# A hybrid decoder layer on one core: where the sixteen value bursts of the sample tokens stand

**Profile.** One profiled execution on the slowest core, in us unless ns is written; L12 is line 12 of the kernel. 1 busy time (PEld: TensorE's weight loads), 2 busy tenths in 40 slices (PEclk: granted clock), 3 DMA queues, 4 the chain that ended last, 5 costly groups with the idle time before them and its releaser, 6 DMA issues. The chain is left out here.

```text
span 1604.3 us, 20812 instructions
## 1 busy us (share of the span) xinstructions
PE 1494.0 (93%) x8219; PEld 1156.8 (72%) x8219; DVE 1100.0 (69%) x1688; ACT 499.0 (31%) x748; POOL 570.7 (36%) x412
## 2 busy tenths in 40 slices
PE   5887999989999998989998989999998899999998
PEld 2332378767888876436766555679998899999997
DVE  1615299999994798999776788856668665564222
ACT  2411422212211222131112444553345444453110
POOL 2000245444336865637034576213111445520000
PEclk8998999999999999999999999999999999999999
DMA  9996145323225887959347676232422232222222
GB/s 345 328 371 209 40 73 111 93 66 92 79 79 179 271 296 257 321 188 357 100 134 272 187 227 192 84 132 94 132 66 86 73 106 84 88 67 73 86 86 79
DMA packets 156275, 248.77 MB, mean 155 GB/s; under 512 B 11885, under 2 KB 104253, under 8 KB 155915
## 3 DMA queue, kind: packets, MB, share of 16 engines
q1 hardware_dynamic: 131086, 164.22, 31.6%
q0 software_dynamic: 23104, 76.16, 15.1%
q10 hardware_dynamic: 1989, 7.07, 1.1%
HBM read 237.58 MB, written 10.20 MB: 154 GB/s over the span
## 5 line engine op out<-in xcount | busy, mean ns | idle before, releaser
L2566 POOL TENSOR_TENSOR w_lo<-w_raw,w_hi 128x1024 fp32r<-128x1024 f32 x65 | 162.7, 2504 | 284.9 <-ACT w_hi L1252 284.8
L659 PE MATMUL ps<-bh,wqr 128*128 128x288 f32 x944 | 208.1, 297 | 7.3 <-DVE wqr L1766 6.6
L1252 ACT ACTIVATE w_hi<-w_raw 128x1024 fp32r<-128x1024 f32 x88 | 91.5, 1040 | 316.9 <-PE ps L610 255.4
L2626 POOL DMA_INDIRECT kv<-cache_k,idxT x128 | 141.7, 1107 | 81.2 <-DVE kprod L2274 48.4
L2626 POOL DMA_INDIRECT kv<-cache_v,idxT x128 | 127.5, 996 | 108.7 <-PE ps L1039 73.4
L659 PEld LDWEIGHTS ps<-bh,wqr 128*128 128x128 f32 x944 | 158.4, 190 | 8.0 <-DVE wqr L1766 6.8
L610 PE MATMUL ps<-h_hi,w_hi 128*128 128x512 f32 x352 | 139.0, 395 | 2.3 <-DVEq L2065 1.3
L610 PE MATMUL ps<-h_lo,w_hi 128*128 128x512 f32 x352 | 137.6, 391 | 0.0
L610 PE MATMUL ps<-h_hi,w_lo 128*128 128x512 f32 x352 | 137.5, 391 | 0.0
L675 PE MATMUL ps<-a_hi,wqr 128*128 128x288 f32 x704 | 121.6, 295 | 0.0
L1022 PE MATMUL ps<-h,wn 128*128 128x288 f32 x448 | 112.6, 412 | 3.1 <-DVE U_p L2106 1.9
(11 more groups left out here) (485 smaller groups left out, 3252.3 us busy)
## 6 DMA issues: line engine op xcount, KB each, us to landing
w_raw<-w_ffn_in SPq DMA_DIRECT2D x56, 512.0 KB, 3.7
wq<-w_ffn_in SPq DMA_DIRECT2D x40, 512.0 KB, 3.6
wn<-w_in SPq DMA_DIRECT2D x36, 512.0 KB, 6.1
qb<-q_scratch SPq DMA_DIRECT2D x64, 256.0 KB, 5.5
ring<-w_ffn_in SPq DMA_DIRECT2D x28, 512.0 KB, 8.9
w_raw<-w_ffn_out SPq DMA_DIRECT2D x24, 512.0 KB, 3.5
wq<-w_ffn_out SPq DMA_DIRECT2D x20, 512.0 KB, 3.5
ring<-w_ffn_out SPq DMA_DIRECT2D x14, 512.0 KB, 11.4
```

The costliest lines, as they stand in the source:

```text
L659: mm = pe.matmul(ps[:, bank + m, 0:HALF], w[:, k, m * P:(m + 1) * P], b[:, j, k, :], start=(j in (0, 1, 5) and k == 0 and fst), stop=(k == ...
L1252: act.activation(w_hi[:, slot, 0:n], w_raw[:, slot, 0:n], ACT.Copy).then_inc(S_("hi_ready"), 1)
L2566: pool.tensor_tensor(w_lo[:, slot, 0:n], w_raw[:, slot, 0:n], w_hi[:, slot, 0:n].bitcast(F32), ALU.subtract)\
L2626: pool.indirect_dma_start(kv[:, n % KV, c, :], None, rows[n // NS], bass.IndirectOffsetOnAxis(ap=idxT[:, c, t:t + 1], axis=0))\
```

**Old kernel.**

- median of 3 runs: 1631.68 us
- the runs: 1618.04 to 1633.34 us
- span of the profiled execution: 1604.3 us
- PE busy over the span: 93%
- DVE busy over the span: 69%
- POOL busy over the span: 36%
- 900 to 960 us (steps 4 to 14): PE, DVE, POOL busy: 51.81, 47.22, 41.54 us
- 960 to 1000 us (steps 14 to 20): PE, DVE, POOL busy: 37.38, 34.46, 24.81 us
- 1000 to 1020 us (steps 21 to 24): PE, DVE busy: 19.63, 19.86 us
- 1040 to 1060 us (steps 27 to 30): PE, DVE busy: 20.00, 11.15 us

**Reference program.**

```python
def gathered_attention(q, k_sel, v_sel, valid):
    logits = jnp.einsum('thd,tkhd->thk', q, k_sel).astype(jnp.float32) * (HEAD_DIM ** -0.5)
    logits = jnp.where(valid[:, None, :], logits, -jnp.inf)
    p = jax.nn.softmax(logits, axis=-1).astype(v_sel.dtype)
    return jnp.einsum('thk,tkhd->thd', p, v_sel)

def merge_branches(x, conv_out, att, gate_c, gate_a, w_aout, w_o):
    B, T = att.shape[0], att.shape[1]
    a = att.reshape(B, T, D_ATTN) @ w_aout
    return x + (gate_c * conv_out + gate_a * a) @ w_o
```

**Patch.** Bursts 4 and 5 leave the loop: burst 4 stands behind the last unit of the projection, ahead of the transposes of the prompt's queries and keys (`qk_turn`), and burst 5 behind them. The other ten follow in steps 1, 3, ... 19. `fill(4)` moves ahead of ScalarE's evacuations of those transposes, and each later fill keeps its distance from its burst. VectorE takes group 0 out ahead of the loop and the others in steps 4, 12 and 20, where it was steps 0, 8, 16 and 24. The output of the groups moves from step 27 to 23, and what VectorE does with it from step 29 to 25.

```diff
@@ -317,9 +317,11 @@
 
         PAIR = ("ping_free", "pong_free")
         N_MIX = 14
-        BURST_AT = (8, 9, 11, 12)
-        STEP_AT = (1, 3, 5, 7, 9, 11, 13, 15, 17, 19, 21, 23)
-        FILL_AT = {2 * (b - 4): b for b in range(5, 16)}
+        BURST_AT = (8, 9, 11, 12, 13)
+        EARLY = len(BURST_AT) + 1
+        STEP_AT = (1, 3, 5, 7, 9, 11, 13, 15, 17, 19)
+        FILL_AT = {2 * (b - EARLY): b for b in range(EARLY, 16)}
+        HEADS_AT = (4, 12, 20)
         HALF_AT = (0, 2, 3, 4, 6, 8, 9, 10, 12, 14, 15, 16, 18, 20, 22, 24, 25, 26, 28, 30)
         THIRDS = ((0, 4), (4, 8), (8, 11))
 
@@ -1120,6 +1122,7 @@
                 if n == 13:
                     pe.wait_ge(S_("us_state"), 2 + 2 * KC)
                     qk_turn()
+                    values(EARLY - 1)
             pe.wait_ge(S_("qkT_evac"), 10)
 
             def gate_half(n, m):
@@ -1188,8 +1191,8 @@
                 if i >= 3:
                     pvalue(i - 3)
                 if i in STEP_AT:
-                    values(4 + STEP_AT.index(i))
-                if i == 27:
+                    values(EARLY + STEP_AT.index(i))
+                if i == 23:
                     pe.wait_ge(S_("mz_ready"), 4)
                     new_values()
                     for g in range(4):
@@ -1593,13 +1596,14 @@
                     fill(3)
                     state_evac()
                 if i == 2:
+                    fill(4)
                     state_out()
             for f in range(8):
                 w, b = f // 4, f % 4
                 act.wait_ge(S_("qkT_done"), f + 2)
                 act.activation((kTp if w else qTp)[:, :, P * b:P * (b + 1)], ps[:, 6 + f % 2, :].rearrange("p (j n) -> p j n", j=4), ACT.Copy)\
                     .then_inc(S_("qkT_evac"), 1)
-            fill(4)
+            fill(5)
 
             def gate_low(i):
 
@@ -2468,13 +2472,14 @@
                 dve.wait_ge(S_("sums_ready"), 4)
                 dve.tensor_scalar(halves(rstd[:, :]), ps[:, 1:3, 0:HALF], 1.0 / DC, EPS, ALU.mult, ALU.add).then_inc(S_("ms_ready"), 1)
 
+            own_heads(0)
             for i in range(33):
                 if i:
                     prompt_quotient(i - 1, (i - 1) % 4)
                 if i < 32:
                     prompt_mask(i // H, i, i % 4)
-                if i in (0, 8, 16, 24):
-                    own_heads((0, 8, 16, 24).index(i))
+                if i in HEADS_AT:
+                    own_heads(1 + HEADS_AT.index(i))
                 if i < 16:
                     choose(3, i, i + 1)
                 if i == 1:
@@ -2489,7 +2494,7 @@
                     if i == 24:
                         dve.wait_ge(S_("us_state"), 2 * KC + 1)
                     conv_sample((i - 24) // 2, i % 2)
-                if i == 29:
+                if i == 25:
                     sample_heads()
             for k in range(KA):
                 dve.wait_ge(S_("parts_hi"), k + 1)
```

**Effect.** New time over old: 1.0055, so slower.

The changed kernel takes 1634.36 us in the median of 16 runs (1626.1 to 1642.1), the kernel before, beside them, 1626.11 us (1618.04 to 1633.34). The ratio is 1.0055 with a 95% interval of 1.0038 to 1.0071: slower by 8 to 9 us (8.3 us between the medians), clear of the scatter.

The account below looks back on a forecast made before the run. Bound by TensorE's order of work and, in the loop's first sixteen steps, by the gathers feeding its bursts. About 9 us lost less 4.3 won gave about 4.5 us more: 1635 us, range 1619 to 1646.

Parts of the forecast that it names:

- 9 less 4.3: Whole kernel: steps 1 to 16 about 9 us later, less about 4.3 us won by moving the heads' output; about 4.5 us more.
- The fall of time in front of the loop: Ahead of the loop: burst 4 at about 873 us, burst 5 about 884 us, loop start some 4 us later than 881.57.
- burst 4 can now run at about 873 us, behind the sigmoids and its fill: Ahead of the loop: GpSimd's 15.87 us pause gets filled, and burst 4 can run at about 873 us.
- Steps 1 to 16 run about 9 us later, at the same period: Loop: burst 6 can't come before about 895 us, against 886.48 before; the period stays, with a burst in every odd step.
- What was won: Heads' output with small neighbours, about 4.3 us, leaves a stretch where PE is full for step 23, where PE has room.
- The two bursts that left steps 21 and 23: Late loop steps: these bursts cost nothing before, as VectorE is gapless there with its convolution taps.
- The other side: First loop steps: gathers catch up if latency sets their period; 4.3 us and some 7 us of waits won, about 1621 us.

**Why the prediction was right, and where it was off.**

The forecast was a change within 1%, a little slower, 4.5 us as the difference of two terms (9 less 4.3 is 4.7): about 9 us lost by the time of step 1 and kept through the first sixteen steps, because the value rows are gathered too late, and 4.3 us won by taking the groups' output out of a stretch where TensorE is full. The measured change is 8.3 us in the medians of 16 runs each (ratio 1.0055, 1.0038 to 1.0071), on the side that was named and about twice the sum. The time forecast, 1635 us, is within 1 us of the 1634.36 measured, and that is luck: the only median at hand for the kernel before was that of three runs, 1631.68 us, which 16 runs put at 1626.11, and these 5.6 us make up for a change that was set too small.

All distances below are counted from TensorE's transposes of the `gpack` tile, which stand ahead of the last unit of the projection and which the change does not touch. The bursts are told by their number, 0 to 15; burst 4 is the first that the change moves. Both kernels, before and changed, were traced twice; the second traces are of runs of 1626.6 and 1633.75 us, near the medians.

**The main cause: TensorE waits for gathered value rows.** Six buffers hold the tokens and a burst needs four, so half of a burst's rows are fetched only after the burst before it. With only half of each token's rows gathered from burst 4 on, and TensorE's work the same, the old order took 1608.63 us and the new one 1610.42 us: of 8.3 us of difference 1.8 were left. From the logits of step 0 to those of step 16 the new order then took 80.9 us against 78.7, where it takes 102.1 against 90.0 with all rows. The medians of the halved kernels are known only to about 0.4% each, so it is the traces that show it.

The last burst tells it in one number. With all rows gathered it starts 152.8 and 150.9 us behind the transposes in the changed kernel, and 151.9 us in the first trace of the kernel before (159.3 in the second, which has a stall of 6.87 us), though it now stands in step 19 and not in step 23. With the rows halved it starts at 138.1 us in the old order and at 121.3 in the new one. So with all rows the bursts end no earlier when they are placed earlier, and the steps around them are held back. Not all of the loss is the rows: with the rows halved the loop still starts 4.2 us later in the new order, and the sums of the convolution's normalization, behind the loop, come 4.4 us later. Halving takes away GpSimd's time and the bytes at once, so these runs do not tell which of the two sets the pace.

**The fall of time in front of the loop: mis-sized.** The prediction had the fifth burst of the sixteen (burst 4) start at 873 us, some 10 us behind the transposes, and the loop late by 4 us. In the traces that burst starts 12.5 and 13.3 us behind them and waits 4.14 and 4.93 us for rows, and the loop is late by 8 to 9 us. The step that failed is "burst 4 can now run at about 873 us, behind the sigmoids and its fill": it looked at the engines and not at the rows. Two things make the rows late. GpSimd is let go some 2 us behind the burst before (2.04 and 1.93 us, and 1.92 us in the second trace of the kernel before; the profile does not show by what), so that the last gather that burst 4 needs starts 5.9 us behind the transposes, where in the first trace of the kernel before the same gather starts 4.3 us behind them. And the burst starts 6.6 us after that gather, in the second trace 7.4 us; for burst 5 it is 3.8 us in both. The rows of GpSimd that fetch the second half of burst 4, first trace:

```profile
880.85 0.95 POOL L2631 DMA_INDIRECT kv<-cache_v,idxT  x1 [2.04 <-remote]
...
884.61 0.95 POOL L2631 DMA_INDIRECT kv<-cache_v,idxT  x1 [0.30 <-issue]
```

Burst 5 follows 11.1 and 11.4 us behind burst 4, as forecast, but takes 3.37 and 3.26 us in place of 1.92. With the 2.1 and 2.9 us by which burst 4 is later than 873, that is most of the 4 to 5 us between the loop's start and the forecast. The gathers of burst 4 fall into the stretch where the prompt's keys and values are stored, a gate is saved and a weight is loaded. In the kernel before a gather took 7.1 us from issue to landing in that stretch and 4.1 us in the first steps of the loop. The issues there, 862 to 873 us, then 880 to 915 us (columns: output and input, queue, kind, count, KB of each, median us to landing):

```profile
o_v_prompt<-vnp SPq DMA_DIRECT2D x4, 256.0 KB, 6.8
o_k_prompt<-kn SPq DMA_DIRECT2D x3, 256.0 KB, 7.2
gate_scratch<-sgb ACTq DMA_DIRECT2D x1, 576.0 KB, 7.7
wn<-w_in SPq DMA_DIRECT2D x1, 512.0 KB, 10.4
kv<-cache_v,idxT POOLq DMA_INDIRECT x9, 7.1
```

```profile
wn<-w_in SPq DMA_DIRECT2D x2, 512.0 KB, 5.4
gate_scratch<-sgb ACTq DMA_DIRECT2D x1, 576.0 KB, 3.1
kv<-cache_v,idxT POOLq DMA_INDIRECT x18, 4.1
```

GpSimd's pause ahead of the loop looked like free time; the DMA engines were far from free in it. The Trainium skill, "DMA: Bandwidth & Descriptors", section "Anatomy of one DMA — SWDGE (gpsimd) path", fits a transfer issued by GpSimd as 2.0 us plus its bytes at 436 KB per us, an estimate of about 2.6 us for 256 KB; the rows here say 4.1 us beside light traffic and 7.1 us beside heavy, and they decide.

**"Steps 1 to 16 run about 9 us later, at the same period": half right.** The burst in step 1 came 11.5 to 12 us later than the one that stood there before, but the period did not hold: the bursts of steps 1 to 15 stand 12.1 and 11.9 us apart in the mean before, and 13.6 and 13.2 us after. From step 0 to step 16 the new order needs 12.1 us more in the second pair of traces: 8.9 us more of idle TensorE and 3.2 us more of busy time. The second part goes with the clock, 0.92 of full speed in the mean against 0.94. Windows of the changed kernel, second trace (columns: stretch, length, then busy us of PE, PEld, DVE, ACT, POOL, then granted clock, DMA share, GB/s): the wait of 4.93 us for burst 4 and the burst behind it, then the wait and burst in step 5:

```profile
880.00:886.50 6.50, 1.60 (x7) 0.93 (x6) 0.00 (x0) 1.98 (x4) 3.89 (x5) 0.78 1.05 395
886.50:890.00 3.50, 3.47 (x16) 0.68 (x16) 0.00 (x0) 0.00 (x0) 0.00 (x0) 0.50 1.04 412
...
901.00:934.00 33.00, 24.55 (x122) 15.72 (x118) 22.95 (x55) 11.41 (x30) 22.14 (x24) 0.96 0.70 209
934.00:938.00 4.00, 3.62 (x17) 0.74 (x17) 0.93 (x3) 2.61 (x3) 1.01 (x1) 0.50 0.86 289
```

Behind both waits the granted clock is 0.50, the 1.2 GHz level, and the burst takes 3.64 us where it takes 1.92 at 2.4 GHz. So these waits cost themselves and most of a burst again, and the buffers come free later by as much. Not every wait does: behind 2.98 and 3.49 us, in step 1 of the two traces, the burst took 1.92 us. The Trainium skill, "TensorE: Matmul & The Clock Gate", section "What's actually happening", says that "the default state is throttled, and activity releases the throttle"; the trace agrees, at 0.50 behind both waits.

**What was won: less than 4.3 us.** The two bursts that left steps 21 and 23 were said to give nothing, as VectorE was gapless there, and the early output of the groups 4.3 us. With the output alone put back late, the kernel took 1642.16 us (ratio to the kernel before 1.0099, 1.0062 to 1.0137), and in the traces its stretch from step 16 to the convolution's sums is 3.3 to 5.2 us longer than the changed kernel's. Against the kernel before, as the prediction meant it, nearly nothing is left: that stretch takes 97.5 us and, less the stall of 6.87 us, 98.6 us before, and 96.2 and 98.1 us after. From step 25 on the changed kernel wins 6.0 us (47.2 to 41.2 us up to the sums). It gives that back in steps 22 to 24 (16.7 and 16.3 us before, 22.7 and 24.4 after), where the output now stands in the place of the last burst and the clock falls. Step 24, from its logits to the next, in the kernel before and in the changed one, second traces, and in the kernel with the output late:

```profile
1036.96:1043.21 6.25, 6.25 (x31) 4.27 (x27) 6.18 (x11) 4.37 (x7) 0.00 (x0) 1.00 0.00 0
```

```profile
1050.09:1060.07 9.98, 9.98 (x29) 6.25 (x28) 5.96 (x11) 4.12 (x7) 0.00 (x0) 0.62 0.00 0
```

```profile
1046.81:1056.40 9.59, 9.59 (x28) 5.92 (x28) 8.46 (x14) 6.59 (x11) 0.00 (x0) 0.64 0.00 0
```

The step takes 6.25 us at full clock in both traces of the kernel before, and 8.6 to 10.0 us at a granted clock of 0.62 to 0.72 in all five traces of a changed order with all rows gathered. In the kernel with the output late, TensorE had waited 2.93 us for VectorE just before it; in the changed kernel a wait of 0.72 us and the small multiplications of the output stood there. Which of these brings the clock down is not separated, but either way a lower clock follows in the steps that lost a burst, and the prediction's sum had no term for it.

**The other side.** The named way to a faster kernel was that the gathers catch up in the first steps, for 1621 us. They did not: of the first five bursts from burst 4 on, all five waited in the second trace (the wait of the last, 4.70 us, is not put down to the rows by the profile) and four in the first, where the other stood behind a stall.

**What stays open.** By step 16 the changed kernel is 20 to 23 us late, and 13.5 us late at the sums in the second traces, yet its median is 8.3 us longer. For that pair the account closes: the kernel before has a stall of 6.87 us in step 17, the changed one reaches the transposes 2.6 us earlier and needs 3.8 us less behind the sums, and 13.5 less 6.4 is the 7.1 us between the two spans. But the code ahead of the transposes does the same on TensorE in all nine traces and ends anywhere from 862.6 to 883.3 us, so two traces of each kernel can't say how the 8.3 us of the medians are made up. Two milder variants were not the way back either. With burst 4 alone ahead of the loop the kernel took 1632.43 us (ratio 1.0041, 1.0015 to 1.0067), against my 0.999 to 1.000. With both bursts ahead and the next only in step 3 it took 1639.96 us (1.0089, 1.0069 to 1.0108), though its one trace, of a run of 1626.5 us, has steps 0 to 8 as short as before. So the waits for rows are shown to carry most of the loss, but that they are lost in the first steps rather than anywhere among the gathers is not. Nor is it shown how much the new order ahead of the loop costs by itself in the kernels with all rows.

**What to carry to other kernels.**

An idle issuing engine is no proof that its transfers can run earlier for nothing: look at what else the DMA engines do in that stretch, and take the time to landing from there and not from a quiet one. Where a ring of buffers holds less than two rounds, moving consumers closer together in front of a pipelined loop can turn its slack into waits, and a wait can be paid again in the clock, as a burst of 3.64 us in place of 1.92 was here. Work of TensorE in a stretch that another engine paces can look free, and still its place in the order bears on the clock of the steps behind it: here the step that lost its neighbouring burst took 8.6 to 10.0 us in place of 6.25. Compare traces from an anchor that the change does not touch, and take a second one of each before a stretch is believed.

**What the runs showed of the hardware that was not expected.**

In four of the nine traces, of changed orders and of the kernel before, nothing that TensorE should release moves for several us, though its rows are there; then ScalarE, VectorE and TensorE go on within 1 us. Here in step 17 of the kernel before, second trace:

```profile
1013.38 0.91 PE L1149 MATMUL ps<-kTp,qTp 64*128 64x384 f32 x2
1016.67 0.16 DVE L2417 RECIPROCAL small<-small 128x1 f32<-128x1 f32 x1
1020.52 0.49 ACT L1635 ACTIVATE pTp<-ps 128x384 f32<-128x384 f32 x1 [7.95 <-remote]
1020.79 0.56 DVE L2411 CUSTOM_DVE_ANT_0 Lp<-ps,bias_new 128x384 f32<-128x384 f32 x1 [3.96 <-remote]
...
1021.16 0.87 PE L1158 MATMUL ps<-ident,Pp 128*128 128x128 f32 x3 [6.87 <-ACT pTp L1635]
```

The logits at 1013.38 last 0.91 us, and VectorE, which needs only them, takes them up at 1020.79. The stall stood in step 2 of the changed kernel's first trace and of the one with the late output, and in step 17 with burst 4 alone ahead. Each time gathers were landing through it. What holds the signals back was not settled. In step 2 GpSimd's gathers went on in the stall; of the 4.9 us by which step 8 then came later than in the other trace of the same kernel, 2.3 were left at step 16. Halving the gathers also took 17 us off the kernel before (1608.63 against 1625.42 us), more than the 10.8 us that TensorE waits for rows in the loop of its first trace.
